# Hybrid attention layer on eight cores: keys of two blocks first, x of block 3 by the short path, residual tiles kept, gates moved early, six weight units cast twice

## Chip, cores and metric

One Trainium2 chip, all 8 cores, one launch. The metric is the device time of the slowest core in microseconds. Each core computes 10,240 tokens (20 blocks of 512, `n_tb = 20`), with no exchange between cores.

## The reference, cut to what matters

```python
h = rms_norm(x, g_pre) * (1 + scale) + shift          # shift, scale, gate = silu(c) @ w_ada + b_ada
qa, ka, va, za, qb, kb, vb, zb, ga, gb = split(h @ w_in)
oa = neighbourhood_attention(qa, ka, va, na_rpb) * silu(za)   # 8 heads, 8 x 16 window, relative bias
ob = sliding_window_attention(qb, kb, vb, sink) * silu(zb)    # 8 query heads, 2 key heads, |t-s| <= 128
merged = sigmoid(ga) * (oa @ w_pa) + sigmoid(gb) * (ob @ w_pb)
y = merged @ w_out
return x + gate * rms_norm(y, g_post)
```

10 sequences of 8192 tokens, D = 1024; each sequence has its own c.

## The kernel before

Five engines run programs written out by hand. All of them walk through one list, `order`, which `work_order` makes: an engine does what it has in each item and skips the rest, with semaphores between them. Instructions of an engine, its DMA issues too, run in the order of the list. An item that TensorE makes in a PSUM bank is a fill (`FILLS`); there are four banks `MM`, taken in turn, so a fill waits until the one four places back is emptied.

For a block k there are 28 steps: 16 of neighbourhood attention (`na_steps`) and 12 of the sliding window (`sw_steps`). A step is `qk` (scores into S, exp on ScalarE, weighting on VectorE) and, two steps later, `pv` (values). Between the steps `work_order` spreads the fills by weight: KB and VB, QB, the z gates (`Z`), for k > 0 the eight feature chunks of the block before (`h_items`: two `G` = gate products with tanh, two `P` = the projections), transposes of block k+2 (`T`, or from block `J_XT` on `H`, which scales x^T tiles without TensorE), `QA` of k+1, `KA` and `VA` of k+2, and the outputs `Y` of k-1. `turn` transposes attention outputs into oT.

Normalisation goes two ways. Blocks below `J_XT` = 3: tile loads `X`, squares `NS` (ScalarE L860, POOL L1260, L1263), copies `NC` into xn (ScalarE L866, for block 1 VectorE L1209), transposes `T` (TensorE L612) with scale and shift in the eviction (ScalarE L879, VectorE L1126 for odd quarters of blocks 0 and 1). Blocks from 3 on: `XQ` loads and `SQ` squares, `RS` on POOL (L1278, L1281), then `RW` writes the row factors to `rrd` in memory, `RB` (L835) reads them back broadcast as RR, `XT` loads x^T, `M` on VectorE (L1215) multiplies XT by RR, `H` (L852) scales into hT. `spread_norms` sets the step of each.

Weights are 17 units (`UNITS`). wbuf has four slots (`NW`), used in turn. The first use of a unit is a casting load from fp32 on POOL's queue (`load_direct`, L1239), after which SP stores the bf16 form to `bf_*` (`store_unit`, L1319); every later use is a plain load by SP (`load_unit`, L1329). A slot is free when its unit's last fill is done, and a casting load into it also waits until its store has landed. Units H0 to H7 (G and P weights) and OUT0, OUT1 are first used in block 1, second in block 2.

Before the list: SP loads eight chunks of w_ada (1 MB each, `wst`), TensorE multiplies them (L701), counted by `s_adamm`; after the sixth it makes T of block 0. POOL issues KA behind the sixth, waits for it, then loads cb (part of `cst`) and VA; QA and KVB follow block 1's squares. ScalarE issues x tiles 4 to 7 behind the seventh. SP then loads the four bias tables `rpbx`. The gate (L724) multiplies eight more w_ada parts (`gst`, SP L1352) in block 1; VectorE finishes it (L1225, L1228).

The end: last `G` and `P` products, then eight `Y` (L772), for each half a square on ScalarE (L920), a product with GG on VectorE (L1171), the row factor on POOL (L1299, L1302), `res` on VectorE (L1182), the store of y on POOL (L1309; the last tile on SP and ScalarE). The output tile i is added to x tile i + 2 in `xr`, which POOL loads (L1245). `th_taken` gives the wait for the two places of `th`.

## Time and profile before

| | us |
|---|---|
| median of three runs | 2677.56 (2575.96 to 2813.78) |
| profiled execution | 2575.91 |
| its span, slowest core (5) | 2574.3 |
| fastest core (0) | 2545.7 |
| TensorE busy | 2505.6 (97%) |
| VectorE busy | 1527.3 (59%) |
| ScalarE busy | 1273.0 (49%) |
| GpSimd busy | 420.8 (16%) |

The span runs from the first to the last instruction of the slowest core; the execution's own time is 1.6 us longer. TensorE being busy says that matmuls are in flight, not that they run at the full clock. Idle time of the other engines costs nothing by itself.

### The profile page before, as it was taken

The numbers are of one execution on the slowest core, as the hardware profiler recorded it, in microseconds if no ns is written. First come the engines' busy times: TensorE is split into PE (matmuls) and PEld (weight loads), VectorE is DVE, ScalarE is ACT, GpSimd is POOL, SyncE is SP. The second block draws the span as 40 slices with busy tenths as digits, with TensorE's granted clock in tenths as the row PEclk, the third lists the DMA queues.
The fourth block names the chain that finished last, engine by engine and source line by source line (L and its number), as shares of the span: only waits on it lengthen the run. The fifth ranks groups of instructions, "written<-read, shape, count | busy, mean of one in ns | idle before, by whom it ended". The sixth has DMA issues, their size and how long they took to land.

```text
span 2574.3 us, 57240 instructions; the slowest of 8 cores (2545.7 to 2574.3 us)
## 1 busy us (share of the span) xinstructions
PE 2505.6 (97%) x18512; PEld 1313.0 (51%) x18512; DVE 1527.3 (59%) x2874; ACT 1273.0 (49%) x2108; POOL 420.8 (16%) x565
## 2 busy tenths in 40 slices
PE   4999999999999999999999999999999999999998
PEld 1453554644555545555544556445546455555443
DVE  1655555667555566665556667555557575555773
ACT  3553545555454545454545454545555554544442
POOL 1002120211111111212121212120212111111122
PEclk8999999999999999999999999999999999999999
DMA  9989865655565565656474747566556566664444
GB/s 254 235 248 237 245 213 178 197 194 195 192 214 188 191 204 181 213 177 217 173 234 149 239 161 230 180 208 201 194 191 197 189 197 199 198 205 157 161 167 147
DMA packets 106892, 511.75 MB, mean 199 GB/s; under 512 B 14352, under 2 KB 14576, under 8 KB 84080
## 3 DMA queue, kind: packets, MB, share of 16 engines
q1 hardware_dynamic: 53328, 322.29, 37.2%
q0 software_dynamic: 25488, 98.99, 12.7%
q10 hardware_dynamic: 27792, 86.82, 12.2%
q8 instruction: 163, 2.67, 0.4%
q14 instruction: 121, 0.99, 0.1%
HBM read 466.44 MB, written 57.22 MB: 203 GB/s over the span
## 4 chain that ended last, share of the span: by engine, by line
PE 92%; DMA 3%; ACT 1%; issue 1%; DVE 1%; POOL 0%; SPq 0%; ACTq 0%; DVEq 0%; POOLq 0%
PE MM L596 30%; PE MM L601 13%; PE MM L762 11%; PE MM L772 10%; PE MM L586 7%; PE MM L576 6%; PE S L645 4%; PE OB L682 3%; PE S L652 3%; PE OB L693 2%; PE MM L745 1%; PE MM L622 1%; DMA wbuf<-w_ada 1%; ACT hT L852 1%; DMA wbuf<-w_VA 1%
## 5 line engine op out<-in xcount | busy, mean ns | idle before, releaser
L596 PE MATMUL MM<-hT,wbuf 128*128 128x512 bf16 x3584 | 865.5, 386 | 5.3 <-ACT hT L852 4.5
L932 ACT ACTIVATE PT<-S 128x1024 bf16<-128x1024 f32 (+1 forms) x560 | 538.5, 962 | 245.3 <-PE S L645 138.7
L910 ACT ACTIVATE th<-MM 128x512 f32<-128x512 f32 x480 | 286.9, 598 | 578.5 <-PE MM L596 366.0
L596 PEld LDWEIGHTS MM<-hT,wbuf 128*128 128x128 bf16 x3584 | 324.3, 99 | 386.3 <-issue 94.7
L601 PE MATMUL MM<-hT,wbuf 128*128 128x256 bf16 x3072 | 374.4, 276 | 2.7 <-ACT hT L852 1.5
L1288 POOL TENSOR_TENSOR mT<-m 128x512 bf16<-128x512 f32 x160 | 211.1, 1319 | 818.5 <-DVE m L1158 818.5
L976 DVE TENSOR_TENSOR PT<-PT,TS 128x1024 bf16<-128x1024 bf16 x230 | 160.4, 697 | 299.6 <-ACT PT L932 299.5
L601 PEld LDWEIGHTS MM<-hT,wbuf 128*128 128x128 bf16 x3072 | 290.4, 99 | 58.0 <-issue 21.5
L762 PE MATMUL MM<-oT,wbuf 128*128 128x512 bf16 x1280 | 317.3, 384 | 1.0 <-DVE oT L1200 1.0
L772 PE MATMUL MM<-wbuf,mT 128*128 128x512 bf16 x1280 | 302.3, 380 | 0.8 <-POOL mT L1288 0.8
L1158 DVE SCALAR_TENSOR_TENSOR m<-th,MM 128x512 f32<-128x512 f32 x320 | 211.5, 684 | 100.0 <-PE MM L762 99.4
L1004 DVE TENSOR_TENSOR PT<-PT,TN 128x768 bf16<-128x768 bf16 (+1 forms) x160 | 118.9, 743 | 194.1 <-ACT PT L932 193.3
L586 PE MATMUL MM<-hT,wbuf 128*128 128x512 bf16 x840 | 198.2, 383 | 7.0 <-DMA wbuf<-w_KA 7.0
L772 PEld LDWEIGHTS MM<-wbuf,mT 128*128 128x128 bf16 x1280 | 114.6, 98 | 133.9 <-issue 18.7
L762 PEld LDWEIGHTS MM<-oT,wbuf 128*128 128x128 bf16 x1280 | 113.2, 98 | 129.8 <-issue 26.5
L920 ACT ACTIVATE TB<-MM 128x512 bf16<-128x512 f32 x160 | 95.7, 598 | 167.6 <-PE MM L772 161.1
L576 PE MATMUL MM<-wbuf,hT 128*128 128x512 bf16 x672 | 162.1, 386 | 7.2 <-DMA wbuf<-w_VA 6.8
L682 PEld LDWEIGHTS OB<-VA,PT 128*128 128x128 bf16 x2560 | 124.4, 98 | 67.9 <-issue 11.7
L1149 DVE SCALAR_TENSOR_TENSOR sz<-th,MM 128x512 bf16<-128x512 f32 x160 | 109.8, 687 | 71.5 <-ACT th L910 70.4
L1000 DVE SCALAR_TENSOR_TENSOR PT<-PT,small,TN 128x768 bf16<-128x768 bf16 (+1 forms) x80 | 96.3, 1204 | 89.0 <-ACT PT L932 88.9
L1171 DVE TENSOR_TENSOR t<-MM,GG 128x512 f32<-128x512 f32 x156 | 107.7, 690 | 63.2 <-ACT TB L920 57.1
L682 PE MATMUL OB<-VA,PT 128*128 128x65 bf16 x2560 | 135.3, 194 | 5.9 <-DVE oabN L1023 5.7
(134 smaller groups left out, 2296.5 us busy)
## 6 DMA issues: line engine op xcount, KB each, us to landing
wbuf<-bf_H SPq DMA_DIRECT2D x152, 768.0 KB, 5.8
xr<-xe POOLq DMA_DIRECT2D x80, 512.0 KB, 4.8
y<-xr POOLq DMA_DIRECT2D x79, 512.0 KB, 4.4
wbuf<-bf_OUT SPq DMA_DIRECT2D x38, 1024.0 KB, 6.2
XQ<-xe ACTq DMA_DIRECT2D x73, 512.0 KB, 4.3
XT<-xt ACTq DMA_DIRECT2D x72, 512.0 KB, 7.9
wbuf<-bf_QA SPq DMA_DIRECT2D x19, 1024.0 KB, 6.3
wbuf<-bf_KA SPq DMA_DIRECT2D x19, 1024.0 KB, 6.0
```

What stands on the lines that cost most here:

```text
L576: m = e.matmul(bank[:, :], lhsT=lhs(kc), rhs=w[:, kc, :], start=(kc == 0), stop=(kc == 7))
L586: m = e.matmul(bank[:, :], lhsT=w[:, kc, c0:c0 + 128], rhs=hT[:, kc, o:o + 512], start=(kc == 0), stop=(kc == 7))
L596: m = e.matmul(bank[:, :], lhsT=w[:, kc, c0:c0 + 128], rhs=hT[:, kc, o:o + 512], start=(kc == 0), stop=(kc == 7))
L601: m = e.matmul(bank[:, a:a + 256], lhsT=w[:, kc, c0:c0 + 128], rhs=block_tokens(k, kc, a, a + 256), start=(kc == 0), stop=(kc == 7))
L682: m = e.matmul(OB[u % 2][:, j * 65:(j + 1) * 65], lhsT=pt[:, (j % 2) * 2 + j // 2, q:q + 128], rhs=VA[:, (k + g) % 2, b, 4 * x + j, :], st ...
L762: m = e.matmul(bank[:, :], lhsT=w[:, pi * 4 + c, 256:384], rhs=oT[:, k % 2, pi * 4 + c, :], start=(c == 0), stop=(c == 3))
L772: m = e.matmul(bank[:, :], lhsT=mT[:, kc, t * 128:(t + 1) * 128], rhs=w[:, kc, :], start=(kc == 0), stop=(kc == 7))
L910: e.activation(out=th[:, i % 2, :], in_=bank[:, :], func=AF.Tanh, scale=0.5).then_inc(s_th, 1)
L932: e.activation(out=pt, in_=sc, func=AF.Exp).then_inc(s_exp, 1)
L976: e.tensor_tensor(out=pt, in0=pt, in1=TS[:, y, :], op=ALU.mult).then_inc(s_p, 1)
L1158: e.scalar_tensor_tensor(out=m12[:, pi, :], in0=th[:, i % 2, :], scalar=1.0, in1=bank[:, :], op0=ALU.add, op1=ALU.mult).then_inc(s_m, 1)
L1288: e.tensor_tensor(out=mT[:, fc, :], in0=m12[:, 0, :], in1=m12[:, 1, :], op=ALU.add).then_inc(s_mT, 1)
```

## The change

Order: KA of block 0 comes with the squares of block 1 between its items, then T(1), all of KA(1), VA(0). `J_XT` becomes 4, so block 3 is loaded as x tiles and transposed; block 4, the first by the x^T path, has RB at step 8 and M at steps 12 to 15. X(2) and X(3) are issued in steps 1 and 2 of blocks 0 and 1. The gate is the first fill of block 1; four of its w_ada parts are loaded behind the copies of block 2. x tiles 2 to 5 stay in xr as residuals of the first four outputs. Of H1, H3, H5, H7, OUT0 and OUT1 the first two uses are casting loads, and SP stores them behind the second. SP issues x tiles 4 to 7, and the y stores of the last block. At the end six gates go ahead of the products, with tanh results in eight more places over XT; three Y sums start on six of eight terms; the last two tiles have their own places for the row sums. `small` grows by 8 columns, `outputs(item, a, b)` is the former matmul loop of Y over terms a to b, and in all waits and tests `first` becomes `cast` (is loaded with a cast) or `kept` (is stored).

```diff
+SECOND = ["H%d" % f for f in (1, 3, 5, 7)] + ["OUT0", "OUT1"]
...
-J_XT = 3
+J_XT = 4
...
-        for si, item in ((1, ("SQ", j, 2)), (2, ("XQ", j, 3)), (4, ("SQ", j, 3)), (4, ("RS", j)), (5, ("RW", j)), (7, ("RB", j))):
+        late = j == J_XT
+        for si, item in ((1, ("SQ", j, 2)), (2, ("XQ", j, 3)), (4, ("SQ", j, 3)), (4, ("RS", j)), (5, ("RW", j)), (8 if late else 7, ("RB", j))):
             out.setdefault(si, []).append(item)
         for c in range(4):
-            out.setdefault((0, 2, 3, 6)[c], []).append(("XT", j, c))
-            out.setdefault(9 + 2 * c, []).append(("M", j, c))
+            out.setdefault((0, 2, 6, 7)[c] if late else (0, 2, 3, 6)[c], []).append(("XT", j, c))
+            out.setdefault((12, 13, 14, 15)[c] if late else 9 + 2 * c, []).append(("M", j, c))
     j = k + 3
     if J_XT <= j <= n_tb:
...
-    order += norm_items(0) + [("distances", o) for o in range(3)] + four("X", 1) + [("slopes", o) for o in range(3)] + four("T", 0) + norm_items(1)
-    order += four("KA", 0) + four("VA", 0)[0:2] + four("T", 1)
-    order += [("VA", 0, 2), ("bias", 0), ("bias", 1), ("tables", 0), ("VA", 0, 3), ("tables", 3)]
-    order += [("KA", 1, 0), ("tables", 1), ("KA", 1, 1), ("tables", 4), ("QA", 0, 0), ("QA", 0, 1)]
-    order += [("tables", 2), ("tables", 5)] + four("X", 2)
+    order += norm_items(0) + [("distances", o) for o in range(3)] + [("slopes", o) for o in range(3)] + four("T", 0)
+    n1 = norm_items(1)
+    order += four("KA", 0)[0:2] + n1[0:1] + [("KA", 0, 2)] + n1[1:3] + [("KA", 0, 3)] + n1[3:] + four("T", 1)
+    order += four("KA", 1) + four("VA", 0)[0:2] + [("bias", 0), ("VA", 0, 2), ("bias", 1), ("VA", 0, 3)]
+    order += [("tables", 0), ("tables", 3), ("QA", 0, 0), ("tables", 1), ("QA", 0, 1), ("tables", 4)]
+    order += [("tables", 2), ("tables", 5)]
     lagging = []
...
         if k == 0:
-            for v, f in zip(four("VA", 1), [("KA", 1, 2), ("KA", 1, 3), ("QA", 0, 2), ("QA", 0, 3)]):
-                first_fills += [v, f]
+            first_fills += [("VA", 1, 0), ("QA", 0, 2), ("VA", 1, 1), ("QA", 0, 3), ("VA", 1, 2), ("VA", 1, 3)]
             fills = first_fills + [("KB", 0), ("VB", 0)] + fills
+        if k == 1:
+            fills = [("gate", 0)] + fills
         fills += four("QB", k) + z_items(k, 0)
-        if k == 1:
-            fills += [("gate", 0)]
...
             for t in range(4):
-                o = 2 if k == 0 else 0
-                norms.setdefault(o + 1 + 3 * t, []).append(("NS", k + 2, t))
-                norms.setdefault(o + 2 + 3 * t, []).append(("NC", k + 2, t))
+                a, b = (4 + 3 * t, 5 + 3 * t) if k == 0 else (6 + 2 * t, 7 + 2 * t)
+                norms.setdefault(a, []).append(("NS", k + 2, t))
+                norms.setdefault(b, []).append(("NC", k + 2, t))
+        if k == 1:
+            for i in range(4):
+                norms.setdefault(1 + i // 2, []).append(("X", 3, i))
         if k == 0:
-            norms.setdefault(0, []).append(("bias", 2))
-            norms.setdefault(1, []).append(("bias", 3))
+            for i in range(4):
+                norms.setdefault(1 + i // 2, []).append(("X", 2, i))
+            norms.setdefault(2, []).append(("bias", 2))
+            norms.setdefault(3, []).append(("bias", 3))
             for i, piece in enumerate((6, 9, 7, 10, 8, 11)):
-                norms.setdefault(1 + i, []).append(("tables", piece))
+                norms.setdefault(3 + i, []).append(("tables", piece))
         total = sum(weight(f) for f in fills)
...
                 return False
-            if f[0] == "T" and si < (14 if k == 0 else 12):
+            if f[0] == "T" and si < (15 if k == 0 else 14):
...
         order += fills
     last = h_items(n_tb - 1)
-    for i in range(LAG):
-        value_step()
-        order.append(last.pop(0))
-    order += [w[1] for w in turns] + last + out_items(n_tb - 1)
+    gates = [it for it in last if it[0] == "G"]
+    products = [it for it in last if it[0] == "P"]
+    value_step()
+    order += gates[0:2]
+    value_step()
+    order += gates[2:6] + [w[1] for w in turns] + products[0:2]
+    for fc in range(1, 8):
+        order += products[2 * fc:2 * fc + 2] + gates[2 * fc + 4:2 * fc + 6]
+    order += out_items(n_tb - 1)
...
            KA[:].rearrange("p a b c -> p (a b c)").bitcast(F32), wbuf[:, 3, :].bitcast(F32), oT_2[:, 0, :], oT_2[:, 1, :]]
-    xb = [xs[:, 0, :], xs[:, 1, :], xr[:, 0, :], xr[:, 1, :], xr[:, 2, :], t1[:], GG[:],
-          m12[:].rearrange("p a b -> p (a b)"), xs[:, 0, :], xs[:, 1, :], XQ[:], xr[:, 3, :]]
-    gst = [xr[:, 0, :], xr[:, 1, :], xr[:, 2, :], t1[:], GG[:], m12[:].rearrange("p a b -> p (a b)"), mT_f[:, 0, :],
-           mT_f[:, 1, :]]
+    xb = [xs[:, 0, :], xs[:, 1, :], xr[:, 0, :], xr[:, 1, :], xr[:, 2, :], xr[:, 3, :], GG[:],
+          m12[:].rearrange("p a b -> p (a b)"), xs[:, 0, :], xs[:, 1, :], XQ[:], t1[:],
+          xs[:, 0, :], xs[:, 1, :], XQ[:], GG[:]]
+    gst = [GG[:], m12[:].rearrange("p a b -> p (a b)"), mT_f[:, 0, :], mT_f[:, 1, :], xs[:, 0, :], xs[:, 1, :], XQ[:], t1[:]]
...
-    first = [nm not in [u[0] for u in units[:j]] for j, (nm, k) in enumerate(units)]
-    n_early = first.index(False)
-    assert sum(first) == len(UNITS)
+    use = [[u[0] for u in units[:j]].count(nm) for j, (nm, k) in enumerate(units)]
+    kept = [u == (nm in SECOND) for (nm, k), u in zip(units, use)]
+    cast = [u <= (nm in SECOND) for (nm, k), u in zip(units, use)]
+    n_early = cast.index(False)
...
+    def y_sums(i):
+
+        return SM_END + 4 * (i % 2) if i >= n_own - 2 else SM_Y + 4 * (i % 2)
+
+    def th_place(i):
+
+        item = C.th_item[i]
+        if item[0] == "G" and item[1] == n_tb - 1:
+            return 2 + (2 * item[2] + item[3]) % 8
+        return i % 2
+
+    def th_tile(i):
+        n = th_place(i)
+        return th[:, n, :] if n < 2 else XT_f[:, (n - 2) * 512:(n - 1) * 512]
+
     def th_taken(i):
-        item = C.th_item[i]
+
+        same = [j for j in range(i) if th_place(j) == th_place(i)]
+        if not same:
+            return None
+        item = C.th_item[same[-1]]
         if item[0] == "Z":
...
-            if first[j]:
-                e.wait_ge(d_wc[units[j][0]], 16)
+            if cast[j]:
+                e.wait_ge(d_wc[units[j][0]], 16 * (use[j] + 1))
             else:
-                e.wait_ge(d_wb[j % NW], 16 * sum(not first[i] for i in range(j % NW, j + 1, NW)))
...
             elif what == "Y":
-                t = item[2]
-                w = unit_of_work(item)
-                bank = bank_of(item)
-                for kc in range(8):
-                    if t == 0 and item[3] == 0 and kc >= 5:
-                        e.wait_ge(s_mT, 8 * k + kc + 1)
-                    m = e.matmul(bank[:, :], lhsT=mT[:, kc, t * 128:(t + 1) * 128], rhs=w[:, kc, :], start=(kc == 0),
-                                 stop=(kc == 7))
-                m.then_inc(s_fill, 1)
+                n = 2 * item[2] + item[3]
+                if k < n_tb - 1:
+                    if n == 0:
+                        e.wait_ge(s_mT, 8 * (k + 1))
+                    outputs(item, 0, 8)
+                elif n == 0:
+                    begun = [("Y", k, 0, 0), ("Y", k, 0, 1), ("Y", k, 1, 0)]
+                    e.wait_ge(s_mT, 8 * k + 6)
+                    for it in begun:
+                        outputs(it, 0, 6)
+                    e.wait_ge(s_mT, 8 * k + 8)
+                    for it in begun:
+                        outputs(it, 6, 8)
+                elif n >= 3:
+                    outputs(item, 0, 8)
...
                 n = x_index(k, item[2])
-                if n == 4:
-                    e.wait_ge(s_adamm, 7)
-                if 4 <= n < 8:
-                    e.dma_start(out=xb[n], in_=xe[n * 128:(n + 1) * 128, :]).then_inc(d_xb[n], 16)
-                if n >= 8:
-                    e.wait_ge(s_xn, 8)
-                    e.dma_start(out=xb[n], in_=xe[n * 128:(n + 1) * 128, :]).then_inc(d_xb[n], 16)
+                e.wait_ge(s_xn, 8)
+                if k == 3:
+                    e.wait_ge(s_fill, C.fill["gate", 0] + 1)
+                e.dma_start(out=xb[n], in_=xe[n * 128:(n + 1) * 128, :]).then_inc(d_xb[n], 16)
             elif what == "XQ":
...
-                    e.wait_ge(*th_taken(i - 2))
-                e.activation(out=th[:, i % 2, :], in_=bank[:, :], func=AF.Tanh, scale=0.5).then_inc(s_th, 1)
+                taken = th_taken(i)
+                if taken:
+                    e.wait_ge(*taken)
+                if th_place(i) >= 2:
+                    e.wait_ge(s_hT, C.hT["H", n_tb, 7])
+                e.activation(out=th_tile(i), in_=bank[:, :], func=AF.Tanh, scale=0.5).then_inc(s_th, 1)
...
                 e.wait_ge(s_t1, 2 * i + 2)
-                e.wait_ge(d_xr[xi], 16 * (i // NXR + 1))
+                if i < NXR:
+                    e.wait_ge(d_xb[i + 2], 16)
+                else:
+                    e.wait_ge(d_xr[xi], 16 * (i // NXR))
...
                 e.wait_ge(s_fill, C.unit_end[units[j - NW]])
-                if first[j - NW]:
+                if kept[j - NW]:
...
                     e.wait_ge(s_adamm, 6)
                     load_direct(0)
-                    e.wait_ge(d_wc[units[0][0]], 16)
+                    e.wait_ge(d_xb[5], 16)
+                    load_direct(1)
                     e.dma_start(out=cbh[:, 0:N_CB], in_=cst[:, N_CA:N_CA + N_CB]).then_inc(d_cb, 16)
-                    load_direct(1)
+                    load_direct(2)
                 if k == 1 and t == 3:
-                    load_direct(2)
                     load_direct(3)
...
+                if k == n_tb - 1:
                     continue
                 e.wait_ge(s_xo, i + 1)
                 e.dma_start(out=y[i * 128:(i + 1) * 128, :], in_=xr[:, xi, :]).then_inc(d_y[xi], 16)
...
             nm, k = units[j]
-            if not first[j]:
+            if not cast[j]:
                 e.wait_ge(s_fill, C.unit_end[units[j - NW]])
-                if first[j - NW]:
+                if kept[j - NW]:
                     e.wait_ge(d_cv[units[j - NW][0]], 16)
-                if k <= 2:
+                if k <= 3:
                     e.wait_ge(d_cv[nm], 16)
                 e.dma_start(out=wbuf[:, j % NW, 0:8 * U_W[nm]], in_=w_bf[nm]).then_inc(d_wb[j % NW], 16)
-            if j > 0 and first[j - 1]:
+            if j > 0 and kept[j - 1]:
                 store_unit(j - 1)
 
...
             e.dma_start(out=wst[kc], in_=wada_r[:, kc, 0:2048]).then_inc(d_wst[kc], 16)
+        e.wait_ge(s_adamm, 6)
+        for n in range(4, 8):
+            e.dma_start(out=xb[n], in_=xe[n * 128:(n + 1) * 128, :]).then_inc(d_xb[n], 16)
         e.wait_ge(s_adamm, 8)
         e.wait_ge(d_xb[7], 16)
         for n, i in enumerate((0, 2, 1, 3)):
+            if n == 2:
+                e.wait_ge(d_wc[units[2][0]], 16)
             e.dma_start(out=rp[i], in_=rpbx[:, i, :]).then_inc(d_rp[n], 16)
-        e.wait_ge(d_wc[units[2][0]], 16)
         for j in range(n_early + 3):
             load_unit(j)
...
         for kc in range(8):
+            if kc == 4:
+                e.wait_ge(s_xn, 12)
...
                 else:
                     e.wait_ge(d_ggd, 16 * 4)
+                    e.wait_ge(s_xn, 16)
                 e.dma_start(out=GG[:], in_=ggd[k // 4:k // 4 + 1, :].broadcast_to([128, D])).then_inc(d_gg, 16)
             load_unit(j)
+        for i in range(n_own - 4, n_own - 1):
+            e.wait_ge(s_xo, i + 1)
+            e.dma_start(out=y[i * 128:(i + 1) * 128, :], in_=xr[:, i % NXR, :]).then_inc(d_ye, 16)
         e.wait_ge(s_xo, n_own)
         e.dma_start(out=y[(n_own - 1) * 128:, 0:512], in_=xr[:, (n_own - 1) % NXR, 0:512]).then_inc(d_yl[0], 16)
         e.wait_ge(d_yl[0], 16)
+        e.wait_ge(d_ye, 16 * 3)
```

## Rows read from the trace of the kernel before

**Rows 1.** The page, busy time by engine: us, share, instructions.
```profile
PE 2505.6 (97%) x18512; PEld 1313.0 (51%) x18512; DVE 1527.3 (59%) x2874; ACT 1273.0 (49%) x2108; POOL 420.8 (16%) x565
```

**Rows 2.** Waits of TensorE, whole span: total, times, longest.
```profile
PE S L701 <- DMA hT<-w_ada: 19.9, 3, 16.4
...
PE OB L682 <- DVE oabN L1023: 5.7, 2, 5.3
PE MM L596 <- ACT hT L852: 4.5, 3, 1.5
```

**Rows 3.** Stretch 600 to 2400: length, busy time by engine, PEclk, DMA share, GB/s.
```profile
600.00:2400.00 1800.00, 1793.25 (x13452) 958.85 (x13451) 1099.83 (x2049) 911.55 (x1506) 295.15 (x383) 0.99 0.59 195
```

**Rows 4.** A stretch of the start, columns as in rows 3.
```profile
62.00:65.00 3.00, 0.20 (x1) 0.15 (x2) 0.00 (x0) 0.00 (x0) 0.00 (x0) 0.50 1.01 199
```

**Rows 5.** Timeline 53 to 86: start, us, what, idle before and its releaser.
```profile
53.70 1.06 ACT L860 ACTIVATE XT<-m 128x1024 bf16<-128x1024 f32 x1 [0.46 <-DMA m<-xe]
...
56.32 0.75 DVE L1209 TENSOR_SCALAR XT<-m,small 128x1024 bf16<-128x1024 f32 x1 [0.85 <-POOL small L1263]
...
64.80 6.34 PE L576 MATMUL MM<-wbuf,hT 128*128 128x512 bf16 x16 [6.81 <-DMA wbuf<-w_VA]
...
70.98 1.95 PE L612 MATMUL MM<-idb,XT 128*128 128x128 bf16 x32
...
85.90 0.34 PE L645 MATMUL S<-QA,KA 64*128 64x192 bf16 x4 [1.01 <-ACT QA L887]
```

**Rows 6.** Timeline of blocks 0 and 1.
```profile
125.82 1.17 ACT L866 ACTIVATE XT<-xr,small 128x1024 bf16<-128x1024 f32 x1
...
150.86 0.39 PE L652 MATMUL S<-QB,KB 64*128 64x512 bf16 x2 [0.64 <-ACT PT L932]
...
202.28 1.90 PE L762 MATMUL MM<-oT,wbuf 128*128 128x512 bf16 x8
...
208.47 0.33 ACTq L835 DMA_DIRECT2D XQ<-rrd  x1
...
222.70 1.23 DVE L1215 TENSOR_TENSOR XT<-XT,XQ 128x1024 f32<-128x1024 f32 x1 [6.25 <-DMA XQ<-rrd]
...
226.88 3.57 PE L762 MATMUL MM<-oT,wbuf 128*128 128x512 bf16 x8
```

**Rows 7.** Stretches of block 1, columns as in rows 3.
```profile
172.00:200.00 28.00, 28.00 (x247) 13.43 (x247) 11.33 (x25) 12.65 (x19) 3.46 (x6) 0.94 0.93 221
...
226.00:250.00 24.00, 23.63 (x141) 9.92 (x140) 13.10 (x21) 7.99 (x12) 6.94 (x9) 0.83 0.99 251
```

**Rows 8.** DMA issues, blocks 1 and 2: KB, median to landing. Last: gate parts.
```profile
wbuf<-w_H POOLq DMA_DIRECT2D x8, 768.0 KB, 13.5
bf_H<-wbuf SPq DMA_DIRECT2D x7, 768.0 KB, 11.1
...
rrd<-small ACTq DMA_DIRECT2D x1, 2.0 KB, 10.0
...
wbuf<-bf_H SPq DMA_DIRECT2D x8, 768.0 KB, 6.9
...
DMA to landing us min/median/max: 5.5/10.7/14.1
```

**Rows 9.** Timeline of the end.
```profile
2506.22 0.38 PE L622 MATMUL MM<-idb,oabS 128*128 128x128 bf16 x4 [1.14 <-DVE oabS L1023]
...
2507.63 3.48 PE L762 MATMUL MM<-oT,wbuf 128*128 128x512 bf16 x8 [1.03 <-DVE oT L1200]
...
2552.25 12.48 PE L772 MATMUL MM<-wbuf,mT 128*128 128x512 bf16 x57 [0.84 <-POOL mT L1288]
...
2565.70 0.20 ACT L920 ACTIVATION_READ_ACCUMULATOR TB<-MM 128x1 f32 x1
...
2568.53 0.63 POOL L1309 DMA_DIRECT2D y<-xr  x1 [3.33 <-issue]
...
2570.46 0.75 DVE L1182 SCALAR_TENSOR_TENSOR xr<-m,small,xr 128x512 f32<-128x512 f32 x1 [3.13 <-POOL small L1302]
```

36 lines of the change are left out of this document (23 added, 13 removed).

## Prediction

> **What bounds the kernel now.** I read the page first: TensorE is busy for 2505.6 us of a span of 2574.3 us [rows 1]. So 68.7 us of idle time is all that a reordering can win, plus what TensorE loses at the lower clock. 2% of the profiled execution is 51.5 us: three quarters of that idle time. Next I read what TensorE waited for [rows 2]. The largest are in the first 65 us: 19.9 us for the first chunks of w_ada (three waits), then for units KA and VA (6.81 us, [rows 5]). After them comes one wait of 5.3 us (5.7 in two pieces) for an output tile of VectorE, and some near 1 us at the end [rows 9]. Last I read the stretches: between 600 and 2400 us TensorE is idle for 6.8 us in all (1800 less its busy time [rows 3]), and the change touches nothing there. So the forecast is a sum over three places: the start, block 1, and the end.
>
> **The start (0 to 86 us).** The w_ada chunks stay first in SP's queue, so the 16.4 us, the other w_ada waits and the wait for KA stay as they are: KA is still issued behind the sixth product, and the DMA engines are full (share 1.01 still at 62 to 65 us [rows 4]). The x tiles 4 to 7 move from ACT's queue behind the seventh product to SP's queue behind the sixth. I give that nothing in the sum: the bytes ahead of KA are the same, and a late KA costs what it is late (bound 0 to 2 us lost).
>
> What changes is what follows KA of block 0. Before, TensorE ends it at 58.0 us (64.80 - 6.81) and waits for VA; VA(0), the transposes of block 1, two items each of KA(1) and QA follow, and the first scores start at 85.90 [rows 5]. After, T(1) and four items of KA(1) come first and need no new weights. But ScalarE now takes the squares of x block 1 between the evictions of KA(0) and no longer ahead of them. An item of eight matmuls is 1.83 us from start to start (1.90 with the drain of the last, as in the row of 202.28 [rows 6]), so the last three items end at 54.4, 56.2 and 58.0 and their evictions of 0.6 us at 55.0, 56.8 and 58.6. Squares of 1.25 us (1.06 in the row, 0.19 for reading the accumulator) stand one behind the first, one behind the second and two behind the third: the fourth starts near 60.0. From its start to the end of its normalisation the old order took 56.32 + 0.75 - 53.70 = 3.4 us, so T(1) can start at 63.4: TensorE is idle for 5.4 us instead of 6.8. After it: transposes and their evictions 3.8 us (1.95 us of transposes [rows 5], then the rest of the eight evictions of 0.7 us that ScalarE and VectorE share), so KA(1) starts at 67.2. Ten items (four KA, four VA, two QA) at 1.83 us are 18.3 us, the eviction of QA 1.0, and the lower clock: the granted clock was 0.50 (1.2 GHz) at the end of the idle time [rows 4], and the 16 matmuls behind it took 6.34 us where 3.7 is usual [rows 5]. The new pause has transposes in it before KA(1), so I take 1.4 us for some 3 us at half clock. First scores at 87.9; but two KA items (3.65 us) that used to lie between the first scores are done by then. Gain 85.9 - (87.9 - 3.65) = 1.65 us; bounds -2 (KA two us late, the clock low for all of KA(1)) and +5 (tiles in early, ScalarE's squares slip in ahead). VA has no cb ahead of it now and half the rpb tables beside it, so it lands before 64.8, where it is wanted only at 74.5: 10 us of cover.
>
> The Trainium skill (TensorE: Matmul & The Clock Gate, Part 1) says that the half rate is the state that the engine rests in and that activity releases it. The trace agrees, 0.50 behind the 6.8 us wait [rows 4]. Were the clock to hold through the new wait of 5.4 us, the sum would be 1.4 us larger.
>
> The four X(2) issues leave ScalarE's queue in front of the first exp and land in steps 1 and 2, beside exp of 1.0 us per 2.4 us step: 0, bounds -1 and +1 (the wait of the first scores was 1.01 us [rows 5]). SQ(3) at steps 17 to 23 of block 0 goes, and with it a wait of the scores for ScalarE of 0.64 us at 150.86 [rows 6]: +0.6.
>
> **Block 1 (172 to 300 us).** Block 3 is no longer scaled by way of rrd and RR. VectorE stood 6.25 us before its first multiplication into XT, because RR was issued at 208.47 and landed 14.2 us later [rows 6]; behind that stood the output tiles, and the values waited 5.3 + 0.4 us [rows 2]; then two products ran at half clock (eight in 3.57 us, where 1.90 is usual [rows 6]). All of it goes: 5.7 + 1.7 = 7.4 us. Against it TensorE gets 32 transposes for T(3), 1.95 us by [rows 5]. ScalarE gets four squares and four copies (4 x 1.25 + 4 x 1.17 = 9.7 us) and loses four squares of XQ (5.0); it is busy for 12.7 of the 28 us from 172 on [rows 7], so this hides; without cover each step would wait its excess. VectorE loses four multiplications of 1.23 us. Net +5.4 us (bounds +2, if the clock and the next late thing, the evictions of T(3) ahead of QA(2), take 1.5 to 3, and +7.4).
>
> The gate moves from the middle of block 1 to its first fill, near 172, with the same matmuls. It needs all eight w_ada parts, which were issued up to 140.3 us and landed within 14.1 us [rows 8]; the last four now also wait for the copies of block 2, which ended at 127.0 [rows 6] and come one step (3 us) later, so before the old issue. They land by about 155: 17 us of cover. Behind this new wait in SP's queue stand KVB, QB and ZA, which nobody wants that early. ScalarE's X(3) issues wait for the gate, with exp of step 1 ahead of them in the queue and later exps behind: 0, bound -3. Retained residuals drop 2 MB of loads; nothing waited for them.
>
> Traffic moves: the stores of H1, H3, H5, H7, OUT0 and OUT1 leave block 1 and their second use in block 2 becomes a cast. In block 1 no wait of TensorE names a weight, with DMA at 0.93 to 0.99 [rows 7]: nothing to win. In block 2 it costs: a cast lands in 13.5 us (median) where a bf16 unit takes 6.9 us in block 2 [rows 8]. A unit is asked for when the one four places ahead ends, that is three units, some 18 us, before use. 13.5 < 18, so 0; bound -12. The RR chain now first runs in block 2, with RB one step later and M at steps 12 to 15 instead of 9: 24.2 us of chain (10.0 for rrd, 14.2 for RR [rows 6, 8]) against seven steps of 4.2 us = 29 us from RW to M. It hides even at block 1's latencies.
>
> The Trainium skill (DMA: Bandwidth & Descriptors, Queues, rings and completion order) speaks against this part: each DMA engine takes turns between the queues that have work, packet by packet, so six casts also slow the bf16 units beside them. The trace agrees as far as it goes: stores of a H unit took 11.1 us in block 1, among the casts [rows 8], against 6.9 for the loads of block 2 without them. By the rule the cover of a bf16 unit in block 2 shrinks from 11 to 7 us, and the sum is the same by both; the second rival below is this mechanism with a price and a chance taken from rows.
>
> **The end.** Four gates (4 x 1.83 us) now stand between the last values and the turn, so its wait of 1.14 us goes; the wait of the first product for VectorE's oT behind it (1.03 us) stays [rows 9]. The half clock of the eight product matmuls (3.48 against 1.90 us) comes after both waits; with one gone I take 1.0 of 1.58. Starting three output sums on six of eight terms hides the 0.84 us for mT. At the very end POOL's sums of squares wait behind its own y stores: ScalarE is done with the last half at 2565.90, POOL stores at 2568.53, and the last xr starts at 2570.46. With the stores on SP, POOL's two steps take 1.0 us and 0.2 of hand-over from 2565.9: 2567.1, and VectorE is free at 2567.3: gain 3.2 us. Together 1.1 + 1.0 + 0.8 + 3.2 = 6.1 (bounds +3.5 and +8).
>
> **Sum.** 1.6 + 0.6 + 5.4 + 6.1 = 13.7 us. The profiled execution took 2575.91 us (span and 1.6 us around it): 2562. The lowest run shown, 2575.96, is the same; the median of the three shown, 2677.56, is 4% above both, nothing in the trace explains it, and I forecast for executions like the profiled one. That is 0.5% faster; by a measurement that tells about 2%, no change.
>
> **Rivals.**
> Less comes through (2570): where one stall goes, the next late thing waits. The evictions of T(3) stand ahead of QA(2) as the hT tiles do in later blocks, where TensorE waited up to 1.5 us each time [rows 2], and ScalarE has 4.7 us more to do; the start gives nothing. Then the end alone counts (6 us). For it: three such waits of hT in the trace. Against: T(2) in block 0 made none.
> Casts late in block 2 (2602, slower): POOL loads H5 only when H1's store has landed, and that store is behind H1's cast and SP's wait. If a cast needs more than the 18 us, each of six comes late; a cast takes 6.6 us more than the row of block 2, 6 x 6.6 = 39.6 us lost, less 13.7 won. It decides once landing plus store (13.5 + 11.1 us [rows 8]) exceeds slot time (four units, 24 us), which it nearly does. Against: block 1 had ten such units, and none was waited for.
> The RR stall moves to block 2 (2569): it takes 29 us of chain; 7 of the gain go.
> More (2548): tiles in early so that T(1) need not wait (+5), and the clock, granted 0.94 and 0.83 in parts of block 1 [rows 7], comes back over some 80 us (+9). For it: 9 MB less traffic. Against: nothing ties this clock to DMA.
>
> **Chances.** Forecast 0.45; less 0.20; casts late 0.10; stall moved 0.07; more 0.18. The range 2540 to 2592 holds the forecast, "less", the moved stall, nearly all of "more", and the milder half of the casts (two or three units late). The bounds of the terms alone give 2550 to 2580. Faster than by 2% (under 2524) needs 51.5 us, which no case gives: 0.05 for what I do not see. Slower by over 2% (over 2627): 0.04. Within: 0.91.
>
> **What would show it.** In the new profile: transposes of block 1 near 63 us, KA(1) right behind, first scores at 86 to 89; no wait for VA; no DMA XQ<-rrd as a releaser between 172 and 300; the gate before 180 without a wait; no wait for wbuf<-w_H or w_OUT between 300 and 430; last xr 2.5 to 3 us behind the last matmul. A wait for weights in block 2, for the gate's parts, or of scores for ScalarE in steps 1 and 2 would make it wrong; and so would a gain in the first 86 us beyond 5 us.

## The result and the profile after

| | before | after |
|---|---|---|
| median of 20 runs, us | 2578.4 | 2570.0 |
| ratio, 95% interval | | 0.9968 (0.9958 to 0.9977) |
| profiled execution, us | 2575.91 | 2569.95 |
| span of the slowest core, us | 2574.3 | 2568.4 |
| mean span of cores 0 to 3, us | 2549.2 | 2543.0 |

Forecast was 2562 with 2540 to 2592, a gain of 13.7 us; 8.4 us came between the medians, 6.0 between the profiled executions. In both, cores 4 to 7 had a lower granted clock (0.98) than cores 0 to 3 (0.99), so I compare stages on cores 0 to 3. The table gives, from each core's trace, the times of the first matmul of KA(0), of the first transpose of block 1 and of the first scores of block 0 ("scores0"); how long block 0 lasts; when block 1 begins and how long it lasts; then block 2, blocks 3 to 18, and the end, from the first scores of block 19 to the end of the span. It is a mean of cores 0 to 3 for the first two lines and of all eight for the experiments, which ran on other chips, all cores alike (the kernel before took 2555.3 to 2556.0 there, median of each set):

```
us                  KA   T(1) scores0 block0 | block1 begins, lasts  block2  3..18  end    span
before             47.5  69.3   83.1   87.2  |     170.3     137.7   122.9  1946.7 171.6  2549.2
after              50.0  64.7   90.1   85.2  |     175.3     126.6   128.6  1946.8 165.6  2543.0
e1_once            49.6  63.8   88.7   85.8  |     174.4     126.6   122.9  1946.8 166.6  2537.4
e3_out_twice       49.7  63.8   87.9   86.0  |     173.8     126.6   122.9  1946.7 165.6  2535.7
e2_x7              47.4  61.6   85.4   89.6  |     175.0     126.6   126.7  1946.9 165.9  2541.1
e4_late_m          47.3  68.7   82.8   87.3  |     170.1     136.8   122.9  1947.3 172.0  2549.1
e9_reload          50.2  64.7   88.4   86.7  |     175.1     132.9   122.9  1947.0 165.8  2543.6
e8_x2_old          48.1  62.5   86.2   91.2  |     177.4     126.8   122.9  1946.7 165.7  2539.4
e10_old_gates      50.3  64.5   88.2   86.4  |     174.6     126.6   128.6  1946.9 167.0  2543.6
e5_old_start       50.3  63.5   78.2   89.2  |     167.4     126.6   126.6  1946.8 165.7  2533.1
e13_squares_first  50.3  59.3   81.6   93.4  |     175.0     126.6   122.9  1946.8 165.7  2537.0
e6_pool_y          50.1  64.5   88.0   85.7  |     173.7     126.6   127.2  1946.7 170.1  2544.4
e12_old_start_out  49.3  63.6   78.1   89.8  |     167.9     126.6   122.9  1946.7 165.7  2529.8
e14_old_start_x7   47.6  66.8   80.6   88.6  |     169.3     126.6   122.9  1946.7 165.6  2531.1
```

The change moved far more than it won. Scores of block 0 begin 7.0 us later, block 0 is 2.0 shorter (it has two KA items, 3.65 us, less to do), block 1 is 11.1 shorter, block 2 is 5.7 longer, the end 6.0 shorter: 7.0 - 2.0 - 11.1 + 5.7 - 6.0 = -6.4, the -6.2 of the spans but for rounding. The page, which answers to [rows 1]:

```profile
PE 2504.4 (98%) x18544; PEld 1316.4 (51%) x18544; DVE 1525.3 (59%) x2870; ACT 1276.2 (50%) x2112; POOL 420.8 (16%) x570
```

The waits of TensorE over the whole span, core 4 (total, times, longest), against [rows 2]:

```profile
PE S L745 <- DMA hT<-w_ada: 19.0, 3, 16.3
PE MM L620 <- DMA wbuf<-w_KA: 9.6, 1, 9.6
PE MM L646 <- DVE XT L1262: 5.2, 1, 5.2
PE MM L630 <- ACT hT L899: 4.5, 3, 1.5
PE MM L630 <- DMA wbuf<-w_H: 2.8, 1, 2.8
```

The 5.7 us for oabN are gone. The transposes of block 1 now wait 5.2 us for a normalised tile (forecast: 5.4), and there is a name that was not in the list of before: w_H, in block 2. The timeline of the start on core 0, against [rows 5]:

```profile
49.96 9.51 PE L620 MATMUL MM<-hT,wbuf 128*128 128x512 bf16 x31 [7.90 <-DMA wbuf<-w_KA]
64.63 3.57 PE L646 MATMUL MM<-idb,XT 128*128 128x128 bf16 x32 [5.17 <-DVE XT L1262]
70.15 7.96 PE L620 MATMUL MM<-hT,wbuf 128*128 128x512 bf16 x31 [1.95 <-DVE hT L1176]
77.95 8.01 PE L610 MATMUL MM<-wbuf,hT 128*128 128x512 bf16 x31
85.79 4.37 PE L630 MATMUL MM<-hT,wbuf 128*128 128x512 bf16 x16
91.17 0.37 PE L689 MATMUL S<-QA,KA 64*128 64x192 bf16 x4 [1.01 <-ACT QA L934]
```

VA has no wait, but the transposes behind the pause took 3.57 us where [rows 5] had 1.95, and another pause follows them.

Blocks 1 and 2 in stretches of core 0: length; busy time of PE, PEld, DVE, ACT, POOL; granted clock; DMA share; GB/s. Before:

```profile
200.00:250.00 50.00, 43.31 (x280) 19.12 (x279) 23.99 (x42) 15.15 (x22) 12.53 (x15) 0.93 1.00 228
300.00:350.00 50.00, 50.00 (x425) 29.79 (x424) 26.64 (x54) 24.14 (x39) 9.69 (x14) 1.00 0.74 233
350.00:400.00 50.00, 48.45 (x364) 25.42 (x362) 31.13 (x54) 29.25 (x51) 7.37 (x7) 1.00 0.56 194
```

After, with a stretch of the start ahead of them:

```profile
64.00:69.00 5.00, 3.57 (x32) 3.33 (x32) 2.06 (x5) 2.89 (x4) 0.50 (x1) 0.50 1.02 226
...
200.00:250.00 50.00, 49.58 (x336) 22.82 (x341) 24.40 (x44) 28.23 (x41) 14.59 (x20) 1.00 0.87 201
300.00:350.00 50.00, 49.52 (x429) 30.00 (x432) 24.89 (x48) 22.54 (x36) 10.42 (x16) 1.00 0.93 230
350.00:400.00 50.00, 43.98 (x317) 23.19 (x318) 28.95 (x50) 27.36 (x49) 9.97 (x10) 0.97 0.86 247
```

The transposes of block 1 ran at a granted clock of 0.50, that is 1.2 GHz. In block 1 TensorE is busy 6.3 us more of 50 and the clock is whole; in block 2 it is busy 4.5 us less, where the DMA engines are now at 0.86 instead of 0.56. Here the timeline of core 1 in block 2, where it was worst:

```profile
339.18 0.55 POOL L1292 DMA_DIRECT2D wbuf<-w_H  x1
340.06 0.32 SPq L1372 DMA_DIRECT2D bf_H<-wbuf  x1
...
357.77 1.89 PE L630 MATMUL MM<-hT,wbuf 128*128 128x512 bf16 x8 [2.90 <-DMA wbuf<-w_H]
358.04 0.53 POOL L1292 DMA_DIRECT2D wbuf<-w_H  x1 [6.06 <-DMA bf_H<-wbuf]
...
374.07 3.57 PE L630 MATMUL MM<-hT,wbuf 128*128 128x512 bf16 x8 [3.70 <-DMA wbuf<-w_H]
```

And its DMA issues between 300 and 440 us (KB, median us to landing), against [rows 8]:

```profile
wbuf<-bf_H SPq DMA_DIRECT2D x6, 768.0 KB, 10.5
wbuf<-w_H POOLq DMA_DIRECT2D x4, 768.0 KB, 15.4
```

The landing of its stores of L1372 between 330 and 380 us, three of them:

```profile
DMA to landing us min/median/max: 3.6/9.3/17.4
```

Two things happen here. The cast of H5 was issued at 339.18 and held by no store; it took 18.4 us to land, and TensorE, ready for it 15.7 us after the issue, waited 2.90 us at 357.77. That wait, of 1.3 to 3.9 us, stands on all eight cores: the cast took 16.8 to 19.4 us where 15.6 to 15.7 were at hand. The cast of H7 behind it shows the chain of my second rival. POOL stood for 6.06 us with it in hand until the store of the unit before it in the slot had landed (issued at 340.06, the one of the three that took 17.4 us). It issued at 358.04, and TensorE waited at 374.07. POOL was held so on four cores, by 2.3 to 6.1 us, but TensorE waited for H7 on core 1 alone.

The bf16 units of this core took 6.6 us before and 10.5 beside the casts. The Trainium skill (DMA: Bandwidth & Descriptors, Queues, rings and completion order) says that a DMA engine alternates packet by packet between the queues with work. The runs agree as far as they go: on core 1 of e3_out_twice, without the casts of the H units, the same loads took 7.8 us.

At the end, core 0, against [rows 9]: the last eviction read of ScalarE, POOL's row factor, the last output.

```profile
2537.81 0.19 ACT L970 ACTIVATION_READ_ACCUMULATOR TB<-MM 128x1 f32 x1
2538.17 0.40 POOL L1352 TENSOR_SCALAR small<-small 128x1 f32<-128x1 f32 x1 [2.35 <-ACT TB L970]
2538.72 0.56 POOL L1355 TENSOR_TENSOR small<-small 128x1 f32<-128x1 f32 x1
2539.52 1.41 DVE L1235 SCALAR_TENSOR_TENSOR xr<-m,small,xr 128x512 f32<-128x512 f32 x2 [0.52 <-POOL small L1355]
```

From the end of ScalarE's read (2538.00) to the last xr it is 1.5 us, where rows 9 had 4.6.

### The profile page after: what moved, and what is told of

Its sections match the earlier page's. It is cut to its first block, busy times and chain, and to the rows that moved or that the text cites. A ratio compares the mean times of both kernels' runs of the same rounds, so it can differ in the third digit from the quotient of the medians.

```text
span 2568.4 us, 57282 instructions; the slowest of 8 cores (2537.9 to 2568.4 us)
## 1 busy us (share of the span) xinstructions
PE 2504.4 (98%) x18544; PEld 1316.4 (51%) x18544; DVE 1525.3 (59%) x2870; ACT 1276.2 (50%) x2112; POOL 420.8 (16%) x570
## 3 DMA queue, kind: packets, MB, share of 16 engines
q0 software_dynamic: 25344, 100.56, 13.7%
## 4 chain that ended last, share of the span: by engine, by line
PE 94%; DMA 2%; ACT 1%; issue 1%; DVE 1%; POOL 0%; SPq 0%; ACTq 0%; DVEq 0%; POOLq 0%
PE MM L630 31%; PE MM L635 13%; PE MM L806 11%; PE MM L655 10%; PE MM L620 7%; PE MM L610 6%; PE S L689 4%; PE OB L726 3%; PE S L696 3%; PE OB L737 2%; PE MM L789 1%; PE MM L666 1%; DMA wbuf<-w_ada 1%; DMA wbuf<-w_H 1%; ACT hT L899 1%
## 5 line engine op out<-in xcount | busy, mean ns | idle before, releaser
L960 ACT ACTIVATE th<-MM 128x512 f32<-128x512 f32 x464 | 277.0, 597 | 538.2 <-PE MM L630 334.5
L1208 DVE SCALAR_TENSOR_TENSOR m<-th,MM 128x512 f32<-128x512 f32 x304 | 200.5, 683 | 69.1 <-PE MM L806 68.2
```

What stands on the lines that cost most here:

```text
L960: e.activation(out=th_tile(i), in_=bank[:, :], func=AF.Tanh, scale=0.5).then_inc(s_th, 1)
L1208: e.scalar_tensor_tensor(out=m12[:, pi, :], in0=th_tile(i), scalar=1.0, in1=bank[:, :], op0=ALU.add, op1=ALU.mult).then_inc(s_m, 1)
```

## The experiments

Edits are against the kernel after, unless said otherwise. Runs without a ratio are read by stage, from the one execution that was profiled, beside the kernel before on the same chip.

**One cast for every unit (e1_once), and two only for OUT (e3_out_twice).**

```diff
-SECOND = ["H%d" % f for f in (1, 3, 5, 7)] + ["OUT0", "OUT1"]
+SECOND = []                     # e1_once
+SECOND = ["OUT0", "OUT1"]       # e3_out_twice
```

> The changed kernel, but every unit is cast once and stored behind its first use, as before the change. Measured so far, mean of eight cores from first scores of block 2 to those of block 3: 123.4 us before, 128.7 us after the change; and 138.0 against 127.5 us for block 1. Theory (late casts): the second casts cost block 2 its 5.3 us, by a POOL issue that waits for the store of the unit two places back. Then block 2 takes 123 to 124 us with no wait for wbuf<-w_H, block 1 keeps its 127.5 within 1 us, and the whole is 5 us faster than the change, ratio to before about 0.995. Rival (the RR chain moved to block 2 costs it): block 2 stays at 128. Rival (the stores were what slowed block 1): block 1 goes back up by several us, and the sum stays the same as that of the change, 0.997.

> The changed kernel, but of the six units only OUT0 and OUT1 are cast twice; H1, H3, H5 and H7 once. Late casts: the waits were all for wbuf<-w_H, with OUT0 and OUT1 far apart from their first use, so block 2 takes 123 to 124 us as with no second cast at all, and block 1 stays at 127.5. Rival (traffic of the second casts, not the order of issues): half of the extra bytes are in OUT0 and OUT1, so block 2 loses 2 to 3 us of the 5.3, 126 us.

Measured: 2542.1 us, ratio 0.9947 (0.9929 to 0.9964), and 2539.16. Block 2 is back at 122.9 in both, and no wait for w_H is left in it. Block 1 stays at 126.6 with all stores in it, although the DMA engines are full for 50 us. The stretch of e3_out_twice on core 0, columns as above:

```profile
200.00:250.00 50.00, 49.15 (x338) 22.97 (x344) 25.47 (x45) 29.16 (x43) 15.34 (x20) 1.00 1.02 243
```

So the second casts of the four H units cost all of the 5.7 us and bought block 1 nothing; those of OUT cost nothing. What the two runs don't tell apart, the casts' own landing and the stores that hold them, the trace above does: the landing on all eight cores, the stores on one.

**x tiles 4 to 7 behind the seventh product (e2_x7).**

```diff
-        e.wait_ge(s_adamm, 6)
+        e.wait_ge(s_adamm, 7)
         for n in range(4, 8):
```

> The changed kernel, but SP issues x tiles 4 to 7 behind the seventh product of w_ada, where ScalarE's queue had them, and not behind the sixth. Measured: the first matmul of KA at 47.2 us before and 50.1 us after (mean of eight cores), first scores at 83.0 and 90.0. Theory (x tiles take KA's share of the DMA engines): KA's first matmul comes back by 2 to 3 us, to 47 to 48.5, x lands later by as much, and the first scores come at 88 to 89. Rival (something else in the order of SP's queue, or which queue has the tiles, delays KA): KA stays at 50 us.

Measured: 2546.29 us. KA starts at 47.4 as before the change, 2.6 us earlier: with the tiles issued behind the sixth product they shared the DMA engines with it. But the 2.6 us did not last. Block 0 took 89.6, and block 1 began at 175.0 again. From ScalarE's waits on core 2, between 80 and 180 us:

```profile
ACT XT L907 <- DMA XT<-xe: 5.2, 1, 5.2
```

ScalarE stood for the first tile of X(2), here and on six other cores (3.8 to 5.2 us in all), and the scores stood behind it.

**The kernel before with its row factors applied late (e4_late_m).** Nothing but the times of RB, of M and of two XT loads of block 3 changes in the kernel before; all traffic stays.

```diff
-        for si, item in (..., (7, ("RB", j))):
+        late = j == J_XT
+        for si, item in (..., (8 if late else 7, ("RB", j))):
...
-            out.setdefault((0, 2, 3, 6)[c], []).append(("XT", j, c))
-            out.setdefault(9 + 2 * c, []).append(("M", j, c))
+            out.setdefault((0, 2, 6, 7)[c] if late else (0, 2, 3, 6)[c], []).append(("XT", j, c))
+            out.setdefault((12, 13, 14, 15)[c] if late else 9 + 2 * c, []).append(("M", j, c))
```

> The kernel before with one thing changed: for block 3, RB moves from step 7 to 8, two XT loads from steps 3 and 6 to 6 and 7, and M from steps 9, 11, 13 and 15 to 12 to 15; x of block 3 still goes by rrd and RR, and every byte of traffic stays. Theory (the RR chain under VectorE's in-order queue is what cost block 1 its time): block 1 falls from 138.0 us (mean of eight cores) to 128 to 130, and the later blocks stay. Rival (DMA traffic of block 1, which the change cut by some 9 MB): block 1 stays above 134 us, because the chain of 24 us only moves or other waits take its place.

Measured: 2555.57 us beside 2555.33 of the kernel before: no gain. Block 1 took 136.8 against 137.7, which is less than the cores of the kernel before differ among themselves (135.1 to 141.6). What TensorE waited for in block 1, core 0, before:

```profile
PE MM L596 <- ACT th L910: 4.9, 1, 4.9
PE OB L682 <- DVE oabN L1023: 1.8, 2, 1.3
PE MM L601 <- ACT hT L852: 1.3, 1, 1.3
```

and in e4_late_m:

```profile
PE MM L597 <- DMA wbuf<-w_H: 6.7, 3, 3.4
PE MM L602 <- ACT hT L853: 1.1, 1, 1.1
```

The waits behind VectorE are gone, and the weights are late instead: 6.2 to 9.9 us on each of the eight cores. The stall had hidden them: TensorE was not there to use the weight. The landings of the last three of the eight H casts say so, counted from the first scores of block 1. On core 0 they landed at 59.8, 67.4 and 76.7 us before, and at 58.0, 67.6 and 76.8 in e4_late_m, although the last was issued 8.5 us earlier there. So neither the stall nor the place of the two XT loads set these times. What the DMA engines had to move is left, and e9_reload below tries it.

**The residual tiles loaded again in block 1 (e9_reload).** OUT cast twice; the first four residual tiles, 2 MB, are loaded as before the change.

```diff
-                if 1 <= fc <= 4 and k > 0:
+                if 1 <= fc <= 4:
...
-                if i < NXR:
-                    e.wait_ge(d_xb[i + 2], 16)
-                else:
-                    e.wait_ge(d_xr[xi], 16 * (i // NXR))
+                e.wait_ge(d_xr[xi], 16 * (i // NXR + 1))
```

> The changed kernel with OUT0 and OUT1 alone cast twice, and with the four residual tiles of block 0 loaded again by POOL in block 1 (2 MB more reads there), as before the change. Without these loads block 1 took 126.6 us. With RR's chain out of the way but all of the old traffic, block 1 took 136.8 us, and TensorE waited 6.2 to 9.9 us for wbuf<-w_H. Theory (block 1 stands at the edge of what its casts can bear, and the traffic removed is what won most of the 10 us): TensorE waits for w_H again, block 1 takes 128 to 131. Rival (only x^T and its order mattered, or the H slots): 126.6 within 0.5 us.

Measured: 2548.3 us, block 1 132.9 against 126.6. Waits and stretch, core 0:

```profile
PE MM L630 <- DMA wbuf<-w_H: 5.8, 2, 3.0
```

```profile
200.00:250.00 50.00, 43.84 (x290) 19.81 (x293) 22.95 (x40) 25.11 (x37) 16.20 (x24) 0.97 1.01 236
```

Two megabytes are worth 6.3 us here. The last three H casts landed at 54.8, 64.1 and 73.5 us of block 1 on core 0, where in e3_out_twice they landed at 52.0, 58.2 and 65.3; they were issued at most 0.7 us later. DMA share says nothing of that: it is 1.01 in this stretch and 1.02 in that of e3_out_twice, where no unit was late.

**The old order ahead of the first scores (e5_old_start).** Only the list of items is undone; x tiles, gate, block 3 and the second casts stay as after.

```diff
-    n1 = norm_items(1)
-    order += four("KA", 0)[0:2] + n1[0:1] + [("KA", 0, 2)] + n1[1:3] + [("KA", 0, 3)] + n1[3:] + four("T", 1)
...
+    order += norm_items(1)
+    order += four("KA", 0) + four("VA", 0)[0:2] + four("T", 1)
+    order += [("VA", 0, 2), ("bias", 0), ("bias", 1), ("tables", 0), ("VA", 0, 3), ("tables", 3)]
+    order += [("KA", 1, 0), ("tables", 1), ("KA", 1, 1), ("tables", 4), ("QA", 0, 0), ("QA", 0, 1)]
...
```

> The changed kernel with only the order of items ahead of the first scores as before the change: squares of block 1 ahead of KA(0), VA(0) ahead of T(1), two items of KA(1) back among the first fills. DMA issues stay as changed. First scores were at 83.0 before and 90.0 after with 3.65 us of KA items moved ahead of them. Theory of the forecast (T(1) and KA(1) first is worth 1.65 us): first scores at 88 (90.0 - 3.65 + 1.65), block 1 begins 1.65 us later than in the changed kernel (175.2), at 176.8. Rival (putting the squares between KA(0)'s evictions costs more than VA's wait): block 1 begins earlier, at 173 or before.

Measured: 2544.32 us, the profiled one of two executions (the other took 2847.50); first scores at 78.2, block 1 begins at 167.4. The timeline of core 0:

```profile
48.98 8.06 PE L621 MATMUL MM<-hT,wbuf 128*128 128x512 bf16 x31 [7.68 <-DMA wbuf<-w_KA]
59.16 3.62 PE L611 MATMUL MM<-wbuf,hT 128*128 128x512 bf16 x16 [2.12 <-DMA wbuf<-w_VA]
62.61 1.95 PE L647 MATMUL MM<-idb,XT 128*128 128x128 bf16 x32
...
78.30 0.34 PE L690 MATMUL S<-QA,KA 64*128 64x192 bf16 x4 [1.01 <-ACT QA L935]
```

VA now made TensorE wait at most 2.1 us on any core (3.3 in e12_old_start_out), where the kernel before waited 5.5 to 8.1. So the change's DMA issues made the new order needless. Not cb alone did it, which the change moves from ahead of VA to behind it: in e14_old_start_x7 below cb is behind VA too, but the x tiles are back behind the seventh product, and the wait is 2.8 to 7.1 us. The 12.9 us between the two kernels on this core are: 3.65 for the two KA items, 1.0 for KA, 2.7 for pauses (5.17 + 1.95 + 1.01 against 2.12 + 0.57 + 1.69 + 1.01), and the rest, 5.5, is for the most part the lower clock: 9.51 against 8.06 for KA(0), 3.57 against 1.95 for the transposes, and 20.0 for the ten items behind, where 18.3 is usual. The stretch of core 0 from VA(0) on, which answers to the 0.50 above:

```profile
59.00:69.00 10.00, 9.27 (x66) 5.73 (x68) 5.09 (x10) 3.73 (x5) 0.00 (x0) 1.00 1.04 202
```

The clock stayed whole through two short pauses of 2.12 and 0.57 us, and was at half behind one of 5.17.

**Squares of block 1 ahead of KA(0) (e13_squares_first).** OUT alone cast twice, and:

```diff
-    order += four("KA", 0)[0:2] + n1[0:1] + [("KA", 0, 2)] + n1[1:3] + [("KA", 0, 3)] + n1[3:] + four("T", 1)
+    order += n1 + four("KA", 0) + four("T", 1)
```

> The changed kernel (OUT0 and OUT1 alone cast twice) with T(1) and all of KA(1) still ahead of VA(0), but the squares and copies of block 1 ahead of KA(0) in the list, as before the change. The new order started its first scores at 88 to 90 us; the old one at 78.2 with 3.65 us less done. Theory (ScalarE's squares between the evictions of KA(0) are what loses the time: T(1) waits 5.2 us for them): the wait ahead of T(1) falls below 1 us, T(1) comes at 60 to 61 instead of 63.8, first scores at 83 to 85, and the clock holds. Rival (TensorE's own order, VA late): T(1) early, but first scores still above 86.

Measured: 2540.12 us. The transposes start at 59.3 with no wait for a tile and the first scores at 81.6, 6.3 us earlier than in e3_out_twice, but block 1 begins at 175.0, 1.2 later. In the timeline of block 0 on core 0 the x tiles of block 2 are late:

```profile
82.89 0.53 POOL L1292 DMA_DIRECT2D wbuf<-w_QB  x1 [26.33 <-DMA bf_KA<-wbuf]
85.06 0.33 ACTq L860 DMA_DIRECT2D XT<-xe  x1
...
100.45 1.06 ACT L907 ACTIVATE XT<-XT 128x1024 bf16<-128x1024 f32 x1 [5.53 <-DMA XT<-xe]
```

X(2) needed 15 us to land, with QB's cast issued 2 us ahead of it. With the old order (e12_old_start_out, core 0) QB's cast comes 6.4 us behind it and the square starts at 91.54:

```profile
79.58 0.33 ACTq L861 DMA_DIRECT2D XT<-xe  x1
...
85.99 0.53 POOL L1293 DMA_DIRECT2D wbuf<-w_QB  x1 [30.30 <-PE MM L621]
91.54 1.06 ACT L908 ACTIVATE XT<-XT 128x1024 bf16<-128x1024 f32 x1 [2.22 <-DMA XT<-xe]
```

QB goes into the slot of KA, and "keys of two blocks first" frees that slot early: with the new order QB's cast waits only for KA's store, with the old one for KA's last items (its releaser is TensorE's L621). On all eight cores of e12 and e5 it is issued 6.4 us behind X(2) and the first square of X(2) starts at 89 to 96; on those of e13 it lies between 2.8 us ahead and 2.2 behind, and the square starts at 99 to 103. Block 1 begins at 161 to 174 on the cores of e12 and e5, and at 173 to 177 on those of e13. No run moved QB's cast alone, so this is argued, and it can't be all: in e14_old_start_x7 QB's cast is 6.4 us behind X(2) on all eight cores, and yet three of them (1, 4 and 7) begin block 1 at 175.1 to 176.3, after 92 to 94 us of block 0, as long as in e13. Core 3 of e5 begins it at 174.3. The longest wait of TensorE in block 0 is there one of 3.2 to 5.3 us for VectorE's oabN at 131 to 133 us, whose cause stays open.

**X(2) back ahead of the first scores (e8_x2_old).** OUT alone cast twice, x tiles 4 to 7 behind the seventh product, and:

```diff
-    order += [("tables", 2), ("tables", 5)]
+    order += [("tables", 2), ("tables", 5)] + four("X", 2)
...
-            for i in range(4):
-                norms.setdefault(1 + i // 2, []).append(("X", 2, i))
```

> The changed kernel with OUT0 and OUT1 alone cast twice, x tiles 4 to 7 behind the seventh product, and the four X(2) issues of block 2's x tiles back ahead of the first scores, where they stood before the change, not in steps 1 and 2. With x tiles 4 to 7 moved alone, the first scores came 4.6 us earlier (85.4), yet block 0 took 89.6 us for 85.1, and ScalarE waited 3.8 to 5.2 us for DMA XT<-xe on seven of eight cores. Theory (X(2) issued too late, behind four weight stores): that wait goes, first scores stay at 85 to 87, block 0 takes 84 to 86, block 1 begins at 170 to 172 instead of 175, and the whole is 3 to 5 us faster than with OUT0 and OUT1 alone: ratio to before 0.992 to 0.993. Rival (block 0 is bound by all its bytes, whatever their order): block 1 begins at 174 or later again.

Measured: 2543.48 us for the profiled execution; the four runs were too far apart (2543.48 to 2756.07) for a ratio. The first scores come at 86.2, no earlier than in e2_x7 (85.4), and block 1 begins latest of all, at 177.4: on seven of eight cores a z unit was late by 0.9 to 5.1 us. On core 0:

```profile
PE MM L628 <- DMA wbuf<-w_ZA: 5.1, 1, 5.1
```

With X(2) issued ahead, the weights came later: under the new order the edit chose only who waits. That the sum of the traffic binds block 0 whatever its order, the rival in the expectation, isn't so: e5_old_start has the same traffic in another order, and block 1 begins at 167.4.

**Old order of the last gates (e10_old_gates), y stores of the last block on POOL (e6_pool_y).**

```diff
 # e10_old_gates
-    value_step()
-    order += gates[0:2]
-    value_step()
-    order += gates[2:6] + [w[1] for w in turns] + products[0:2]
...
+    for i in range(LAG):
+        value_step()
+        order.append(last.pop(0))
+    order += [w[1] for w in turns] + last + out_items(n_tb - 1)
 # e6_pool_y
-                if k == n_tb - 1:
+                if i == n_own - 1:
                     continue
...
-        for i in range(n_own - 4, n_own - 1):
-            e.wait_ge(s_xo, i + 1)
-            e.dma_start(out=y[...], in_=xr[:, i % NXR, :]).then_inc(d_ye, 16)
```

> The changed kernel with the item order of the last block's end as before: one gate behind each of the last two values, then the turn, then gates and products in pairs. SP's y stores, the eight places for tanh and the three output sums started on six of eight terms stay. The time from the first scores of the last block to the end was 173.3 us before and 167.8 after (mean of eight cores, first chip), 165.7 after on the second chip. Forecast: the gates ahead are worth 1.1 us of wait and some 1.0 of clock, so 2 us come back: 167.5 to 168. Rival (the wait only moves, since the product behind the turn waits anyway): within 0.5 us of 165.7.

> The changed kernel with the y stores of the last block back on POOL's queue; all else stays. The time from the first scores of the last block to the end is 165.7 us on this chip after the change (mean of eight cores) and 172.0 with the end of before; the old gate order alone gave 167.0. Forecast: the stores on POOL cost 3.2 us, because POOL's row factor waits behind a store: 168.9. Rival (VectorE or the landing of the last store ends the kernel anyway): within 1 us of 165.7.

Measured: 2548.41 us and 2550.09. The end takes 167.0 and 170.1, against 165.7. In e10_old_gates on core 6 the wait of the turn is back, but the products behind it run at the full clock (seven in 1.89):

```profile
2487.23 0.38 PE L661 MATMUL MM<-idb,oabS 128*128 128x128 bf16 x4 [1.13 <-DVE oabS L1068]
2488.64 1.89 PE L801 MATMUL MM<-oT,wbuf 128*128 128x512 bf16 x7 [1.03 <-DVE oT L1248]
```

On all eight cores of e10_old_gates they do. So the gates are worth 1.3 us, about the wait itself. In e6_pool_y on core 0 POOL's store stands ahead of the row factor:

```profile
2532.18 0.19 ACT L970 ACTIVATION_READ_ACCUMULATOR TB<-MM 128x1 f32 x1
...
2534.73 0.63 POOL L1362 DMA_DIRECT2D y<-xr  x1 [2.09 <-DVE xr L1235]
2535.41 0.30 POOL L1352 TENSOR_SCALAR small<-small 128x1 f32<-128x1 f32 x1
...
2536.66 1.42 DVE L1235 SCALAR_TENSOR_TENSOR xr<-m,small,xr 128x512 f32<-128x512 f32 x2 [1.88 <-POOL small L1355]
```

4.3 us from ScalarE to the last xr against 1.5; with the drain of the last store behind it, 4.4 us on the span.

**The best of these (e12_old_start_out, e14_old_start_x7).** Old start order as in e5_old_start and OUT alone cast twice; e14 also has e2_x7's edit.

> The changed kernel with the old order of items ahead of the first scores and with OUT0 and OUT1 alone cast twice: both parts that lost time taken out, all else kept. The old order alone had first scores at 78.2 and block 1 at 167.4 us (mean of eight cores), but block 2 at 126.6 us; the single cast of the H units alone had block 2 at 122.9 us. If both add up: block 1 begins at 167, blocks 1 and 2 take 126.6 and 122.9, mean span 2529.5 us, slowest core 2537 to 2540, ratio to before 0.991 to 0.993, better than the changed kernel by 0.3 to 0.5%. If instead block 0 gives the earlier start back: mean span 2535, ratio 0.994.

> As the run with the old order of items and OUT0 and OUT1 alone cast twice, and also x tiles 4 to 7 behind the seventh product, not the sixth. KA's first matmul came 2.7 us earlier by that alone (47.4 for 50.1). If the start is bound by KA and the rest follows: first scores at 76, block 1 at 165, span 2 us less than without. If block 0 is bound by what lands later (block 2's x tiles, ZA), as it was with the new order: block 1 begins at 167 to 168 again and the spans are equal within 1 us.

Measured: 2537.32 us, ratio 0.9930 (0.9917 to 0.9943), and 2539.01, ratio 0.9932 (0.9916 to 0.9948): both are faster than the kernel before by the same amount within the noise, and their intervals lie below that of the change (0.9958 to 0.9977), which was timed on another chip and not beside them. Against e1_once, timed in another set, e12 is lower by 4.8 us, but the intervals of the two ratios overlap; by stage, block 1 begins 6.5 us earlier.

## Why the prediction was right or wrong

The time fell in the range and on the side that was forecast, within 2%. The sum was less good than that: only the end came as forecast, and it in part by luck. The first two terms together were 7.3 us too high, block 1 was 5.7 too low and block 2 5.7 too high, and in part these cancelled.

- **The start, forecast +1.65, measured -3.35** (7.0 later, 3.65 of it for the two KA items). The wait for the tile (5.4 forecast, 5.17 measured) and the time from the end of KA(0) to the first scores (29.9 forecast, 31.7 on core 0) were near. Two steps failed. "The bytes ahead of KA are the same": the tiles joined them, and held KA up by 2.6 us (e2_x7), where my bound was 2. And the gain was counted against an old order that waits 6.8 us for VA; but with the DMA issues of the same change the old order waits at most 2.1 (e5_old_start). The right base was the old order with the new DMA issues.
- **Block 0, forecast +0.6, measured -1.7** (87.2 - 3.65 = 83.5 would be no change, and it took 85.2). The step that put the X(2) issues at 0 counted instructions on ScalarE. In the kernel after their square stands at step 4 and made no wait; but under the new order, as soon as the start is made faster, their landing and that of ZA take it back (e2_x7, e13, e8). The loss of the kernel after itself was not taken apart by a run.
- **Block 1, forecast +5.4 and measured +11.1.** The stall went as forecast, but the term that priced it at 7.4 us failed: removed by itself it was worth 0.9 us, less than cores differ (e4_late_m). The step "Retained residuals drop 2 MB of loads; nothing waited for them" failed too: they were worth 6.3 us (e9_reload, with part of the rest done), as the loads made the weights late. The remaining 3.9, between e4_late_m and e9_reload, is for the other edits of block 1, x^T and gate among them, which no run separates; 1.95 of transposes are already taken off that. The stores that left block 1 were put at nothing, and with the stores of the H units back it lasts 126.6 as well (e3_out_twice).
- **Block 2, forecast 0 and measured -5.7.** The step "13.5 < 18, so 0" failed in both of its terms: the cast of H5 took 16.8 to 19.4 us to land, and had 15.6 to 15.7 from issue to use. The rival "casts late" named such a cast, but gave the store's chain as the reason, and that made TensorE wait on core 1 alone, for H7. Its condition, landing plus store above 24 us of slot time, was already met by the numbers beside it, 13.5 + 11.1 = 24.6, so "which it nearly does" was misread, and 0.10 was a small chance for it. The rival's price of 39.6 was too high. I charged six units; OUT cost nothing, and of the four H units one or two were late (1.3 to 6.6 us of waits a core), followed by some microseconds of half clock.
- **The end, forecast +6.1 and measured +6.0.** The y stores were forecast at 3.2; the tail behind the last matmul shrank from 9.7 to 6.4 (3.3), while the single edit undone cost 4.4. The gate wait went (1.3 measured, 1.1 forecast). The clock term of 1.0 was wrong: I took 3.48 us from the one core of [rows 9]. On five of the eight cores of before the products run at the full clock, on the other three the first eight take 2.57 to 3.48; and with the old order of gates they run at it on all eight (e10_old_gates), so no run shows that the order of the gates decides it. Between e4_late_m and e10_old_gates lie 1.8 us of TensorE's time; 0.84 is the wait for mT, which is gone, and 1.0 is left; of that, the half clock on three cores of e4_late_m, 1.7 us on each, is 0.6 in the mean. The right total rests partly on that, which is luck.
- **The rival "less comes through"** named 2570 and the median is 2570.0, but its mechanism isn't what happened: no eviction of T(3) held QA(2) (in e3_out_twice no wait of TensorE in block 1 is over 0.5 us), and the start didn't give nothing, it cost.
- **The bounds.** Added up as the prediction gives them, the bounds of the terms are 2554 to 2588 us and not 2550 to 2580. The measured time lies in both.
- **The gate early, RR in block 2: 0, and so measured.** The gate ran on core 4 at 176.28 without a wait for its parts, and no wait for rrd is left.

What stays open: why with the old order block 1 begins at 167 to 169 (means of e5, e12 and e14) and with the new one at 174 to 177, whatever is changed ahead of it. The place of QB's cast fits e13_squares_first, not three cores of e14_old_start_x7, and wasn't tried alone.

## What to carry to other kernels

A wait that the profile doesn't show may be hidden under one that it does: before pricing a stall at its length, ask of every transfer due behind it whether it had landed by then, above all where the DMA share is near 1. In such a stretch count megabytes moved, and not only waits: 2 MB out of block 1 were worth 6.3 us, and the stall behind VectorE taken alone 0.9, which isn't told from nothing. But megabytes alone don't decide either: the H units' stores could stay in block 1 at no cost. And price an edit against the kernel that holds the other edits; a reordering meant to cover a late transfer is worth nothing once another edit of the same change has made the transfer early.

## What the runs showed of the hardware

The DMA share doesn't tell a stretch that is just served from one that is short: 1.02 with no unit late, 1.01 with 5.8 us of waits. Wait for wait, the same 1.03 us ahead of the first products of the end was followed by half clock on core 5 (3.48 us for eight) and by the full clock on five others (seven or eight in 1.89 where they stand in one row). The same kernel took 2578.4 us (median of 20) in the first set and 2555.3 to 2556.0 in the later ones; in the first one die's granted clock was 0.98 in the profiled execution, in the later ones both had 0.99. Cores 0 to 3 of the first set spend as long on blocks 3 to 18 (1946.7 us) as the cores of the later ones (1946.7 to 1947.3), so stages can be compared between the sets where medians can't.
